# Other up pairs computed half ahead, and a new order of the first pair, in a two-layer mixer and feed-forward kernel

## The edit

The halved pairs are 2, 5 and 8 where they were 0, 2 and 4. The first pair, now full, is issued by a function of its own: the first token half of both tiles, then the second half of both, and only the latter waits for the second half's normalised rows. ScalarE and VectorE run the steps up to pair 9 as straight code, where they ran six so and the rest in a loop; the order within `up_tile` stays.

```diff
--- before.py
+++ after.py
@@ -58,7 +58,7 @@
 WSTEP = 128
 
 IN_FIRST = (0, 1, 2, 3, 4, 10)
-UP_FIRST = (0, 2, 4)
+UP_FIRST = (2, 5, 8)
 U_INA, U_IN, U_UQ, U_MIX, U_OUT, U_UPA = 0, 6, 18, 20, 52, 60
 U_FFN, U_DOWN = (66, 96), (88, 118)
 NU = 134
@@ -967,11 +967,12 @@
                     copy(HH[:, j, :] if isinstance(j, int) else tile(HH, j), HX[:, :]).then_inc(S["h_hi"], 1)
 
                 for hf in range(2):
-                    first = 2 * len(UP_FIRST) if hf == 0 else 0
+                    first = UP_FIRST[-1] + 2 if hf == 0 else 0
                     for j in range(first):
                         up_tile(hf, j, D, UP_FIRST.index(j) if j in UP_FIRST else None)
-                    with act.Fori(first, FH - 1) as j:
-                        up_tile(hf, j, D)
+                    if first < FH - 1:
+                        with act.Fori(first, FH - 1) as j:
+                            up_tile(hf, j, D)
                     up_tile(hf, FH - 1, UW, last=hf == 1)
 
                     act.dma_start(o_tail[l, hf], TAIL[:, :, :]).then_inc(S["stored"], 16)
@@ -1084,6 +1085,21 @@
                     among = {0: (4, lambda: feature_sum(n, 1)), 2: (4, lambda: square_sum(n, 1))}.get(a) if n >= 0 else None
                     tile_of(l, u0 + a, SPLIT_OF[u0 + a], m0 + a // 2, a % 2, DT, of(XH), of(XL),
                             parts="n_lo" if a == 0 else None, before=ln(n + 1, 0, 0), at0=at0, only=(0,), among=among)
+
+            def first_pair(l):
+
+                def out(par):
+                    return lambda half: PS[:, 2 * par + half, (1 - half) * (512 - HT):(1 - half) * (512 - HT) + HT]
+
+                slot = [SPLIT_OF[U_FFN[0] + par] for par in range(2)]
+                for par in range(2):
+                    pe.wait_ge(S["w_lo"], l * NU + U_FFN[0] + par + 1)
+                    pe.wait_ge(S[f"mm_free{par}"], CREDIT[f"mm_free{par}"] + l * NM + M_FFN[0])
+                    halves(range(DT), (0,), weights_of(slot[par]), of(XH), of(XL), out(par), DT - 1)
+                for par in range(2):
+                    halves(range(DT), (1,), weights_of(slot[par]), of(XH), of(XL), out(par), DT - 1,
+                           (lambda k: pe.wait_ge(S["n_lo"], ln(2 * l + 1, 1, 0) + k + 1)) if par == 0 else None)\
+                        .then_inc(S[f"mm_done{par}"], 1)
 
             ident = C["ident"]
             for l in range(DEPTH):
@@ -1401,12 +1417,13 @@
 
 
                 for hf in range(2):
-                    first = 2 * len(UP_FIRST) if hf == 0 else 0
-                    for j in range(first):
+                    first = UP_FIRST[-1] + 2 if hf == 0 else 0
+                    if hf == 0:
+                        first_pair(l)
+                    for j in range(1, first):
                         for par in range(2):
                             tile_of(l, U_FFN[0] + 2 * j + par, SPLIT_OF[U_FFN[0] + 2 * j + par], M_FFN[0] + j, par, DT, of(XH), of(XL),
-                                    parts="n_lo" if j == par == 0 else None, before=ln(2 * l + 1, 1, 0), at0=512 - HT,
-                                    only=(1,) if j in UP_FIRST else (0, 1))
+                                    at0=512 - HT, only=(1,) if j in UP_FIRST else (0, 1))
                     with pe.Fori(first, FH) as j:
                         for par in range(2):
                             tile_of(l, U_FFN[hf] + 2 * j + par, par, M_FFN[hf] + j, par, DT, of(XH), of(XL), at0=512 - HT)
@@ -2033,11 +2050,12 @@
                     if hf == 1:
                         dve.wait_ge(S["stored"], (l * N_STORES + 6) * 16)
                         past(dve)
-                    first = 2 * len(UP_FIRST) if hf == 0 else 0
+                    first = UP_FIRST[-1] + 2 if hf == 0 else 0
                     for j in range(first):
                         up_tile(hf, j, D, halved=j in UP_FIRST)
-                    with dve.Fori(first, FH - 1) as j:
-                        up_tile(hf, j, D)
+                    if first < FH - 1:
+                        with dve.Fori(first, FH - 1) as j:
+                            up_tile(hf, j, D)
                     up_tile(hf, FH - 1, UW, last=hf == 1)
                     if hf == 0:
                         for m in range(DT):
```

## The computation

```python
def conv_ffn(h, prefix, w_up, conv_w, conv_b, w_down):
    a = h @ w_up                       # 1024 -> 5632
    T = a.shape[1]
    ext = jnp.concatenate([prefix.astype(a.dtype), a], axis=1)
    c = conv_b + conv_w[0] * ext[:, 0:T]
    for k in range(1, CONV_W):         # CONV_W = 3
        c = c + conv_w[k] * ext[:, k:k + T]
    gate, up = jnp.split(c, 2, axis=-1)
    y = (jax.nn.silu(gate) * up) @ w_down
    return y, ext[:, -(CONV_W - 1):]

# per layer l
    xp = layernorm(ALPHA * xp + mix_p, ln1_g[l], ln1_b[l])
    ffn_p, conv_tail_p = conv_ffn(xp, zeros, w_up[l], conv_w[l], conv_b[l], w_down[l])
    xp = layernorm(ALPHA * xp + ffn_p, ln2_g[l], ln2_b[l])
```

## Baseline

| what | value |
|---|---|
| median of three runs | 2092.1 us (2090.99 to 2094.69) |
| time of the profiled execution | 2088.29 us |
| its span | 2086.5 us |
| PE busy | 2022.8 us, 97% |
| DVE busy | 1210.1 us, 58% |
| ACT busy | 801.7 us, 38% |
| matmuls of line 1011 on the chain that ended last | 68% of the span |
| PE waits for VectorE's weight remainders, 596 to 720 us (layer 0) | 4.2 us, 3 times |
| the same, 1620 to 1790 us (layer 1) | 4.6 us, 3 times |
| VectorE idle ahead of the taps of pair 3's second tile (668.75 us) | 0.89 us, waiting for ScalarE's eviction |
| ScalarE's evictions of stashed halves | 12, median 412 ns |

### Its profile

How to read it: one execution, slowest core, us unless ns; L and a number is a source line. 1 busy time by engine, 2 the same in 40 slices (tenths; PEclk the granted TensorE clock), 3 DMA queues, 4 the chain that set the end, 5 groups by cost and what they waited for, 6 DMA issues and landing times.

```text
span 2086.5 us, 42833 instructions
## 1 busy us (share of the span) xinstructions
PE 2022.8 (97%) x17322; PEld 1872.2 (90%) x17322; DVE 1210.1 (58%) x2108; ACT 801.7 (38%) x1516; POOL 244.2 (12%) x262
## 2 busy tenths in 40 slices
PE   7999999999999999999999999999999999999997
PEld 7976667999998999999999766689999989999997
DVE  4864445333587652666868554453335876436666
ACT  4444345222244432334454433342223543323344
POOL 0026661000000000000002366500000000000000
PEclk9999999999999999999999999999999999999999
DMA  7349995222423232225445599932223222322251
GB/s 258 122 157 361 364 357 220 81 80 80 127 66 104 79 105 68 80 80 177 133 144 177 197 374 364 367 139 81 80 81 108 92 92 81 102 73 80 80 201 71
DMA packets 86257, 317.29 MB, mean 152 GB/s; under 512 B 10288, under 2 KB 15280, under 8 KB 85744
## 3 DMA queue, kind: packets, MB, share of 16 engines
q1 hardware_dynamic: 44208, 161.13, 23.5%
q0 software_dynamic: 37152, 144.98, 18.7%
q10 hardware_dynamic: 4768, 9.37, 1.4%
HBM read 307.13 MB, written 7.26 MB: 151 GB/s over the span
## 4 chain that ended last, share of the span: by engine, by line
PE 86%; DVE 5%; DMA 3%; ACT 3%; issue 1%; POOL 1%; DVEq 1%; PEldq 0%; ACTq 0%; SPq 0%; PEld 0%; POOLq 0%
PE PS L1011 68%; PE PS L1285 5%; PE PS L1255 5%; DMA m_WS<-in_w_units 2%; DVE m_WL L1427 2%; DMA m_RAW<-in_cache_wide,m_IDXS 2%; PE PS L1276 1%; PE PS L1266 1%; ACT m_WH L514 1%; POOL m_RAW L498 1%; PE PS L1308 1%; PE PS L1324 1%; PE PS L1315 1%; ACT m_PT L514 0%; PE PS L1302 0%
## 5 line engine op out<-in xcount | busy, mean ns | idle before, releaser
L1011 PE MATMUL PS<-m_XS,m_WH 128*128 128x288 f32 x5120 | 915.4, 296 | 24.8 <-DVE m_WL L1427 17.1
L1011 PEld LDWEIGHTS PS<-m_XS,m_WH 128*128 128x128 f32 x5120 | 762.7, 189 | 32.2 <-DVE m_WL L1427 20.0
L1011 PE MATMUL PS<-m_XS,m_WL 128*128 128x288 f32 x2560 | 581.3, 296 | 0.0
L1427 DVE TENSOR_TENSOR m_WL<-m_WS,m_WH 128x1024 fp32r<-128x1024 f32 (+1 forms) x268 | 347.3, 1296 | 206.4 <-ACT m_WH L514 197.6
L514 ACT ACTIVATE m_WH<-m_WS 128x1024 fp32r<-128x1024 f32 (+1 forms) x268 | 298.8, 1116 | 333.6 <-PE PS L1011 284.2
L1011 PEld LDWEIGHTS PS<-m_XS,m_WL 128*128 128x128 f32 x2560 | 422.1, 189 | 0.0
L498 POOL DMA_INDIRECT m_RAW<-in_cache_wide,m_IDXS x256 | 242.9, 949 | 330.9 <-PE PS L1285 99.0
L1011 PE MATMUL PS<-m_HH,m_WH 128*128 128x288 f32 x704 | 203.3, 296 | 5.2 <-DVE m_X L1492 4.9
L1011 PE MATMUL PS<-m_HL,m_WH 128*128 128x288 f32 x704 | 202.2, 295 | 0.0
L1011 PE MATMUL PS<-m_HH,m_WL 128*128 128x288 f32 x704 | 179.8, 296 | 0.0
L1011 PEld LDWEIGHTS PS<-m_HH,m_WH 128*128 128x128 f32 x704 | 132.8, 189 | 6.3 <-DVE m_WL L1427 5.3
(11 more groups left out here) (276 smaller groups left out, 2718.2 us busy)
## 6 DMA issues: line engine op xcount, KB each, us to landing
m_WS<-in_w_units SPq DMA_DIRECT2D x216, 512.0 KB
m_WS<-in_w_units SPq DMA_DIRECT2D x48, 704.0 KB
m_RAW<-in_cache_wide,m_IDXS POOLq DMA_INDIRECT x256, 6.1
m_X<-in_x_t SPq DMA_DIRECT2D x6, 576.0 KB, 7.9
m_WS<-in_w_units SPq DMA_DIRECT2D x4, 576.0 KB
x_save<-m_X POOLq DMA_DIRECT2D x2, 1152.0 KB, 4.7
m_X<-x_save SPq DMA_DIRECT2D x4, 576.0 KB, 6.5
out_y<-m_X SPq DMA_DIRECT2D x8, 288.0 KB, 2.2
```

The lines of the kernel that those rows point to most:

```text
L1011: mm = pe.matmul(out(half), w(part, k), x(k)[:, half_of(half)], start=(k == 0 and part == 0 and x is xh), stop=(k == last and part == 1))
L1427: return dve.tensor_tensor(out, x, hi.bitcast(F32), ALU.subtract)
```

## Measured

New time over old: 1.0047, so close to no change.

The changed kernel takes 2103.33 us (median of ten runs, 2099.94 to 2105.15), the kernel before in the same rounds 2093.25 us (2088.47 to 2098.65). The ratio is 1.0047, 95% interval 1.0034 to 1.0059: about 10 us slower. The prediction was 2103 us.

What follows compares the result with a forecast made beforehand. TensorE was taken to bound the kernel. Per layer, +3.8 us idle and +1.7 to +3.4 of clock drops made +11 to +14 over two layers (+8 if the clock falls no oftener): 2103 us, range 2096 to 2109.

Steps and rivals of the forecast that it cites:

- Latency and not throughput: Up stage: VectorE's late remainder, not lack of throughput, makes TensorE wait; each halved pair behind a full one loses about 2.2 us.
- The strongest rival: Waits at halved pairs are VectorE's backlog; some 4 us per layer and the clock drop vanish, 2084 us; faster by over 0.2%: 0.06.
- The gap per halved pair: Up stage, halved pair behind a full one: remainder takes 5.6 us, first tile covers 3.2; about 2.2 us lost wherever it stands.
- The lag of 0.72 us at pair 2: TensorE's idle time of 0.72 us at halved pair 2 in layer 0's up stage before the change; it goes.
- The wait behind the full first pair: Remainder comes 4.8 us after the eviction begins; only 3.2 us lie between the two tiles' ends: 1.6 us more.
- the early halves gain nothing: First pair: early halves bring no gain against the added wait, as TensorE does not wait for the second half's rows today.
- The sum: Idle per layer after: 3 x 2.2 + 1.6 = 8.2 us against about 4.4, so +3.8.
- The clock: Up stages: clock drops behind two or three gaps a layer instead of one, +1.7 to +3.4 us more per layer.

## Looking back

### Why the prediction was right, and where its reasons were not

**The main cause.** The change makes the kernel 10 us slower (2103.33 against 2093.25 us, ratio 1.0047, interval 1.0034 to 1.0059) because each halved pair behind a full one makes TensorE wait for ScalarE and VectorE, and there are now three such pairs a layer where there were two, plus a wait behind the new first pair: 9.1 us idle a layer against 4.2 and 4.6. A halved pair is one whose first token half was computed ahead, so that each of its two tiles takes TensorE 3.2 us in place of 6.4. Between the eviction of the full pair's second tile and the end of the weight remainder (the low part, made by VectorE) for the first tile of the pair behind the halved one, ScalarE and VectorE, each in its program order, need 8.1 us (654.12 to 662.25 in layer 0); TensorE has 6.4 us of work for a halved pair. On the way, the remainder for the halved pair's second tile is done after 5.6 us, while the pair's first tile covers 3.2, and that makes the gap of 2.45 us. (With this gap TensorE is busy or waiting for 8.9 us, so no second wait shows at the end of the 8.1.) With two of the three convolution taps left out of this stretch it took 6.5 us and that remainder 3.9, the gaps of 2.44 us fell to 0.79 and the time to 2092.26 us. With the same taps left out just ahead of the stretch the time was 2103.5 us, unchanged.

**Latency and not throughput: right.** The forecast said that a halved pair costs its gap wherever it stands. With halved pairs 0, 3 and 6 in the kernel before, and its first pair kept, the gaps behind full pairs were 2.44 us again and the time 2094.49 us, the same as before (1.0007, 0.9996 to 1.0019). The strongest rival was that the waits are VectorE's backlog and vanish when halved pairs are spread, with 2084 us. It is excluded by this run, and by the one with the taps left out ahead of the stretch: VectorE had less to do around the same pairs and the gaps stayed at 2.44 us.

**The gap per halved pair: 2.2 us forecast, 2.44 to 2.46 measured.** A little small: the forecast's own two figures, 5.6 us until the remainder and 3.2 of cover, give 2.4; the 2.2 lies between that and the one long gap of layer 0, 2.06 us. The lag of 0.72 us at pair 2 in the kernel before was forecast to go, and went.

**The wait behind the full first pair: 1.6 us forecast, 1.76 measured.** The remainder for pair 1 came 4.87 us after the eviction, with 3.2 us between the two tiles' ends. That the early halves gain nothing held too: with the changed kernel's first pair done tile by tile, each tile with both halves, it took 2099.76 us, without this gap and without a new one.

**The sum.** The added idle time was forecast at 3.8 us a layer and was 4.7 (9.1 against 4.24 and 4.64). The clock was forecast to fall behind two or three gaps a layer in place of one; it fell behind two and three. The terms read from the two profiles add up to 13.7 us, and the medians differ by 10.1. So the forecast of +11 us, the low end of its sum of 11 to 14, comes this close partly by luck: the idle term was too small, and the medians lie nearer together than the two profiles. Runs of the same kernel lie 5 us apart for the changed kernel (2099.94 to 2105.15 us) and 10 for the kernel before (2088.47 to 2098.65).

**Where its reasons fell short.** The forecast followed the chain only as far as one instruction: the remainder that comes 5.6 us after an eviction, behind three taps and the product. Those 5.6 us set the gap in this kernel, and the sum needed no more. But the conclusion drawn from it for the experiments, that the remainder's place is what costs the time, was wrong. With the remainder moved ahead of the later taps the changed kernel took 2107.7 us and the kernel before 2101.78 us, each slower, where some 2081 us and 8 to 12 us under the kernel before were expected. In the changed kernel the gap went from the halved pair's second tile (2.45 us) to the first tile of the next pair (2.92 us), because the early remainder delays the product, its high part on ScalarE and the next eviction queued behind it: 9.4 us instead of 8.1 for the whole stretch, 3.0 more than TensorE's 6.4. Whether another order of ScalarE's steps, with the eviction ahead of the product's high part, would shorten the stretch was not tried.

**The clock.** Half speed here is the step from 2.4 to 1.2 GHz: within the slow stretches a matmul followed the one before after 0.24 us in place of 0.13. In the up stages of the traces before and after the granted clock stayed at 1.00 behind the gaps up to 1.76 us, and fell behind seven of the eight of 2.06 us and more. The same gap of 2.45 us was followed by a fall in five of six cases of the changed kernel and in three of six with the first pair tile by tile. The Trainium skill, page "TensorE: Matmul & The Clock Gate", section "The HAM clock gate", calls the window in which activity is judged free-running, so that the moment of a change depends on where in it the work falls. The traces fit this, as gaps of one length came out both ways, but no run here shows that it is the reason.

### What to carry to other kernels

When TensorE waits for a helper engine at a short tile, follow the helper engines' program order until the next point where TensorE needs them, and compare that whole stretch with TensorE's work in it. The one instruction it waited for can be moved and the wait turns up one tile later. To tell a chain from a backlog, cut the same work once inside the suspected stretch and once just ahead of it. An order by halves that brings the ends of two tiles together (here 3.2 us apart in place of 6.4) takes cover away from whatever is made between those ends.

### What the runs showed of the hardware that was not expected

**The price of a gap.** A gap of 2.4 us in an otherwise gapless stretch of matmuls mostly cost 4 us: the gap, and 1.4 to 1.7 us of slow clock behind it (granted clock 0.61 to 0.68 over 4.4 us). In the up stages, gaps of 2.4 to 2.9 us were followed by such a fall in 5 of 6 cases in the changed kernel, 4 of 6 with taps left out in the first tile, 3 of 6 with its first pair tile by tile, and 4 of 6 with its remainder moved ahead; in the kernel before in its only case, in 4 of 4 with its remainder moved ahead, and in 3 of 4 with halved pairs 0, 3 and 6. That is 24 of 33. The gap of 2.48 us in the last down product, outside the up stages, was followed by a fall in the changed kernel (0.66) and by none in the kernel before (1.00). The runs do not show what sets one such gap apart from another of the same length.

**A second pace at full clock.** In long stretches without a gap TensorE issues its matmuls at one of two paces, with the granted clock at 1.00 in both. The number behind "PE busy" in brackets is the matmuls in 50 us; first the kernel before, then the changed kernel, then the changed kernel with two taps left out in the second tile of the full pairs ahead of a halved one ("the cut" below):

```profile
1810.00:1860.00 50.00, 50.00 (x382) 50.00 (x381) 13.49 (x12) 10.98 (x11) 0.00 (x0) 1.00 0.20 65
...
1910.00:1960.00 50.00, 50.00 (x381) 49.95 (x380) 34.16 (x60) 19.65 (x40) 0.00 (x0) 1.00 0.27 84
```

```profile
1810.00:1860.00 50.00, 50.00 (x382) 50.00 (x382) 12.73 (x12) 10.84 (x11) 0.00 (x0) 1.00 0.24 79
...
1910.00:1960.00 50.00, 50.00 (x374) 49.98 (x373) 33.44 (x59) 19.66 (x40) 0.00 (x0) 1.00 0.27 84
```

```profile
1810.00:1860.00 50.00, 50.00 (x374) 50.00 (x373) 13.48 (x12) 10.98 (x11) 0.00 (x0) 1.00 0.20 62
...
1910.00:1960.00 50.00, 50.00 (x374) 50.00 (x373) 34.03 (x58) 18.31 (x38) 0.00 (x0) 1.00 0.24 75
```

It is 381 or 382 at one pace and 374 at the other, 131 and 134 ns per matmul, 2% apart. The profile shows no wait of TensorE for another engine in these stretches. The changed kernel changes over between the two stretches, the kernel with the cut is at 374 in both, and in layer 0 the same shows (800 to 850 us: 380 before, 381 after, 374 with the cut; from 850 us on 374 in all three). This is as large as what is at stake here. Compared matmul by matmul, the kernel with the cut leads the changed one by 7.4 us at the start of layer 0's down product and by 5.6 some 90 us later, and in layer 1 by 13.5 us at 1790 and by 11.1 at 1950: 4.2 us lost by the pace. Within the up stages it ran at the slow pace as well (184 matmuls in 24.48 busy us, 665 to 690 us, against 192 in 25.00). So the pace accounts for the larger part of what the cut's 17.2 us of saved gaps and clock did not bring, 6.1 us by the medians and 7.5 by the profiles. The clock in the last down product is another part, 1.7 us (0.96 over 84 us against 0.98 over 83). What sets the pace stays open. That the slower pace starts earlier because the stretch ahead of it is denser was not tried, and one run speaks against it: with the remainder moved ahead the kernel before had larger gaps than without the move, and it was at 374 from 800 us on too.
